# Channel mixer of a hybrid decoder block: two plain pairs of weight tiles instead of three ahead of the seven-product pairs

## The diff under test

`NSTD`, the number of plain pairs in the first half, goes from 3 to 2, so blocks 4 and 5 take the seven-product form. The eight `norm_u` steps are given out over four plain blocks, two after each, where before they stood behind the first five of six (2, 1, 2, 1, 2).

```diff
-        NSTD = 3
+        NSTD = 2
         NBLK = NF
@@
-            KK = {0: (0, 1), 1: (2,), 2: (3, 4), 3: (5,), 4: (6, 7), 5: ()}
+            KK = {0: (0, 1), 1: (2, 3), 2: (4, 5), 3: (6, 7)}
             for hf in range(2):
                 for blk in range(NBLK):
```

## What the kernel has to compute

```python
D_MODEL, SEQ, D_FF = 2048, 2048, 5632
h = h + jnp.concatenate([ya, yd], axis=-1) @ w_out[i]
# ---- SwiGLU channel mixer ----
u2 = rms_norm(h, g_ffn[i])
h = h + (jax.nn.silu(u2 @ w_gate[i]) * (u2 @ w_up[i])) @ w_down[i]
```

## Where the time went without the edit

| what | value |
|---|---|
| median time | 3186.61 us |
| lowest time | 3183.88 us |
| profiled execution: its own time | 3181.45 us |
| profiled execution: span of the slowest core (core 6) | 3179.9 us |
| TensorE busy (matmul) | 3054.3 us, 96% |
| VectorE busy | 1550.0 us, 49% |
| share of the chain that ended last: TensorE, L790 and L832 | 31% and 18% |
| loads from hbuf, 1205 to 1320 us: 512 KB each, median from issue to landing | 8.9 us |
| granted TensorE clock, 1210 to 1360 us | 1.00 |
| granted TensorE clock, 56 to 64 us, where TensorE was busy 4.47 of 8 us | 0.62 |

### One profiled run, no edit

How to read it: one execution, slowest core, us unless ns; L and a number is a source line. 1 busy time by engine, 2 the same in 40 slices (tenths; PEclk the granted TensorE clock), 3 DMA queues, 4 the chain that set the end, 5 groups by cost and what they waited for, 6 DMA issues and landing times.

```text
span 3179.9 us, 49061 instructions; the slowest of 8 cores (3164.2 to 3179.9 us)
## 1 busy us (share of the span) xinstructions
PE 3054.3 (96%) x17100; PEld 1522.1 (48%) x17100; DVE 1550.0 (49%) x2431; ACT 1066.2 (34%) x1904; POOL 677.6 (21%) x604
## 2 busy tenths in 40 slices
PE   5888899999989999999999999999999999999998
PEld 2445566666555444444444444444444444444443
DVE  6777555555553115766665222156666640002454
ACT  4676666666674222122222011022222211112111
POOL 4512200000001330122222111122222221211333
PEclk9999999999999999999999999999999999999999
DMA  7321211110333787545454788745454457777652
GB/s 208 97 56 38 43 22 35 22 35 7 74 116 100 193 202 189 103 86 92 81 93 79 172 170 178 154 97 93 82 92 85 88 105 141 149 154 157 206 162 100
DMA packets 86367, 346.23 MB, mean 109 GB/s; under 512 B 9104, under 2 KB 17552, under 8 KB 70128
## 3 DMA queue, kind: packets, MB, share of 16 engines
q0 software_dynamic: 28768, 177.68, 32.7%
q1 hardware_dynamic: 57360, 165.42, 15.8%
HBM read 455.72 MB, written 64.49 MB: 164 GB/s over the span
## 4 chain that ended last, share of the span: by engine, by line
PE 87%; DVE 5%; issue 3%; DMA 2%; ACT 2%; SPq 1%; DVEq 0%; POOL 0%; ACTq 0%; POOLq 0%
PE psall L790 31%; PE psall L832 18%; PE psall L603 7%; PE psall L738 7%; PE psall L852 6%; PE psall L688 4%; PE psall L669 3%; PE psall L623 3%; PE psall L770 3%; DMA arena<-xT 1%; DVE arena L1094 1%; PE psall L870 1%; DMA arena<-w_down 1%; DVE arena L1141 1%; PE psall L612 1%
## 5 line engine op out<-in xcount | busy, mean ns | idle before, releaser
L790 PE MATMUL psall<-arena 128*128 128x512 bf16 x4592 | 993.1, 379 | 4.5 <-DVE arena L1244 4.5
L790 PEld LDWEIGHTS psall<-arena 128*128 128x128 bf16 x4592 | 449.6, 98 | 547.8 <-issue 7.5
L832 PE MATMUL psall<-arena 128*128 128x512 bf16 x2816 | 610.0, 380 | 3.9 <-DMA arena<-w_down 3.9
L603 PE MATMUL psall<-arena 128*128 128x512 bf16 x1600 | 482.7, 383 | 10.2 <-DVE arena L1094 8.6
L832 PEld LDWEIGHTS psall<-arena 128*128 128x128 bf16 x2816 | 275.9, 98 | 337.6 <-issue 6.5
L987 ACT ACTIVATE arena<-psall 128x512 f32<-128x512 f32 x246 | 146.9, 597 | 669.6 <-PE psall L790 666.0
L942 ACT ACTIVATE arena<-psall 128x512 bf16<-128x512 f32 (+3 forms) x640 | 320.4, 534 | 133.7 <-PE psall L673 64.3
L1333 DVE TENSOR_TENSOR arena<-psall,arena 128x512 f32<-128x512 f32 x64 | 41.3, 686 | 519.6 <-PE psall L832 519.6
L852 PE MATMUL psall<-arena 128*128 128x512 bf16 x1024 | 228.7, 382 | 3.9 <-DMA arena<-vbuf 3.9
L688 PE MATMUL psall<-arena 128*128 128x129 bf16 x2176 | 226.9, 221 | 1.9 <-DVE arena L1166 0.6
L669 PE MATMUL psall<-arena 128*128 128x512 bf16 (+3 forms) x640 | 223.2, 350 | 4.0 <-ACT arena L942 2.2
(11 more groups left out here) (164 smaller groups left out, 3246.1 us busy)
## 6 DMA issues: line engine op xcount, KB each, us to landing
arena<-hbuf SPq DMA_DIRECT2D x96, 512.0 KB, 9.2
arena<-w_gate POOLq DMA_DIRECT2D x44, 1024.0 KB, 8.1
arena<-w_up POOLq DMA_DIRECT2D x44, 1024.0 KB, 8.1
arena<-w_down POOLq DMA_DIRECT2D x64, 704.0 KB, 8.3
hbuf<-arena SPq DMA_DIRECT2D x64, 512.0 KB, 8.1
arena<-w_in POOLq DMA_DIRECT2D x17, 1024.0 KB, 8.5
arena<-xT SPq DMA_DIRECT2D x16, 1024.0 KB, 9.3
arena<-xT SPq DMA_DIRECT2D x32, 512.0 KB, 6.3
```

Of the source, the lines that this page charges most:

```text
L603: mm = pe.matmul(ps[b], lhsT=wB[wi % 3][:, k, c0:c0 + 128], rhs=uT[:, k, tc * 512:tc * 512 + 512], start=k == 0, stop=k == 15)
L790: mm = pe.matmul(ps[bank], lhsT=weights[:, k0 + k, c0:c0 + 128], rhs=u[:, k, :], start=first and k == 0, stop=done and k == 7, skip_group_ ...
L832: mm = pe.matmul(ps[bb[t]], lhsT=wd[q % 3][:, f % 22, :], rhs=aT[:, f, t * 512:t * 512 + 512], start=f == 0, stop=f == NF - 1)
```

## Expected

The prediction took TensorE to bound the kernel: 14.5 us of wait less 3.5 us saved gives 11 us, plus 1 to 3 us for loads and 0 to 3 us for the clock, about 13 us more: 3199 us, range 3193 to 3206.

## Timing with the edit

The kernel now needs 0.71% more time.

The changed kernel took 3210.71 us (median; lowest 3205.64 us) against 3186.61 us before. The ratio is 1.0071, 95% interval 1.0053 to 1.0089, so about 23 us slower (0.0071 x 3187). The profiled execution took 3205.64 us, its slowest core (now core 0) 3204.1 us.

A forecast was written before the change was run, and what follows sets the result against it.

The forecast's parts named there:

- Direction and mechanism: TensorE's wait ahead of the first seven-product block outweighs the saved matmuls: about 13 us longer, within 2% at 0.97.
- The saving: On TensorE, two blocks of 56 instead of 64 matmuls take out 16 at about 0.22 us: 3.5 us saved.
- VectorE's chain: Before the first seven-product block: steps, results and weight sums take some 54.5 us, ending near 1285; TensorE waits about 14.5 us.
- The loads of h: Norm steps on VectorE: loads issued when the step two earlier ends land late, lengthening the wait by 1 to 3 us.
- The clock: Behind TensorE's gap the granted clock, which read 0.62 at about half-time work, may drop: 0 to 3 us.
- The way to the other side: Later slack takes up TensorE's wait, or the norm steps end in time; only the saving stays, 3183 us.

## Review

### Why the prediction was wrong

- **Direction and mechanism: right.** The forecast was that 16 fewer matmuls save 3.5 us, and that the first seven-product block waits much longer than that for the eight norm steps on VectorE, so that the kernel gets slower. Measured: 23 us slower (3210.71 against 3186.61 us, ratio 1.0071, interval 1.0053 to 1.0089), within 2%, as forecast. The forecast was 3199 us, at most 3206.
- **The saving: right.** A plain block takes 13.8 us and a seven-product block 12.1 us: 3.4 us for the two.
- **VectorE's chain: right.** It was summed from steps of 4.5 us, results and weight sums to a wait of 14.5 us. TensorE's wait less VectorE's waits for loads is 14.2 to 14.8 us on the eight cores, and with four weight blocks loaded only to a sixteenth the whole wait was 14.5 to 14.9 us. It is the order of the work as much as its amount: with four of the five sums of each step left out, 10.8 us of work in all, the wait was still 9.5 to 9.9 us on the six cores whose loads came in time, because the last two steps stand behind the fourth block's results.
- **The loads of h: the step that failed.** Each norm step reads two loads of h of 512 KB. The prediction granted 1 to 3 us in all for loads that land after their step is due; they cost 10.8 us on the slowest core of the profiled execution, 5.5 to 12.6 us over the cores. It priced one step, the fifth, by setting 8.9 us, the median landing of a load on the slowest core before, against 7.5 us from issue to use. The fifth step was late by 3.2 us, near the allowance, but the two before it and the one behind it were late by 0.3, 2.6 and 4.7 us, for which the sum had nothing. The term that was too small is the landing: a step waits for the later of its two loads, and for two of these steps that load took 15.3 and 16.2 us. The 1 to 3 us themselves came from a second slip, since the time from issue to use was under-counted: the loads go out when the four reads of the step two earlier are done and not when that step ends, and where no load came late, with four weight blocks loaded only to a sixteenth, the fifth step began 9.3 us after its loads were issued, so loads of 8.9 us would hardly have been late at all.
- **What the trace before already showed.** Single loads took up to 12.3 us there on the slowest core, and on core 3 VectorE already waited 4.5 us for loads of h. The DMA engines were nearly full in parts of the stretch (share 0.97 from 1240 to 1250 us and from 1260 to 1280 us on the slowest core, 0.75 from 1250 to 1260 us). With the steps closer together a late load has less time until it is due, and the loads took longer as well: their median landing over the cores was 6.8 to 10.3 us before and 10.1 to 13.3 us after.
- **What makes them late.** With four weight blocks cut to a sixteenth of their loads, the waits for h vanished (0.2 us on one core, none on seven), and the median landing was 5.1 to 8.7 us. With two more buffers, so that four steps' loads were issued at once, five cores lost all or nearly all of their load wait, while three kept 9.2 to 12.5 us of it, and the kernel still took 3209.58 us, 20.9 us above the kernel before as timed beside it. So the loads lack bandwidth, which the weight loads take, more than early issue. Why some cores moved 179 to 209 GB/s and others 219 to 230 GB/s with DMA engines as busy stays open, and so does whether the limit lies in the engines or in the memory behind them.
- **The clock: inside its allowance.** The prediction allowed 0 to 3 us for a clock drop behind the gap. The granted clock fell to 0.50 in TensorE's pause, still read 0.50 from 1297 to 1299 us, when work was back, and 1.00 from 1301 us; the first block behind the pause took 2.2 us longer. The Trainium skill describes in "TensorE: Matmul & The Clock Gate", section "Part 1: The HAM clock gate (the "warmup" mystery)", a gate that is throttled by default and opened by activity, with half rate and full rate as its states; the trace shows these two, 0.50 in the pause and 1.00 with steady matmuls, though not which of them is the default.
- **The way to the other side** (later slack takes up the wait, or the steps end in time, and 3183 us remain) did not come about. Packing the steps while keeping the third plain pair cost nothing that shows (ratio 0.9993, interval 0.9978 to 1.0008), since there the sixth block ended after the last step although VectorE had waited 9.3 us for loads on one core. With the pair gone, nothing covers the wait.

The main cause of the measured slowdown: the third plain pair was the cover for a norm that VectorE could not finish within four blocks. Without it TensorE stood 25.0 us, 14.2 us by VectorE's order of work and 10.8 us by loads of h that the weight loads on their way at the same time made late, and the clock took 2.2 us more, against 3.4 us saved.

### What to carry to other kernels

Work that looks dearer per block may be the cover for preparation that must end first: before shortening it, lay out the preparing engine's program order in full, with every result that stands between the steps, and compare its end with the new start. When the same loads are asked for in less time, look at the DMA share of that stretch; if it is near 1, price what must arrive in it, all queues together, and not the median landing time of one load, and see on every core whether a wait for such loads is there already. A gap of TensorE costs more than its length, here 2.2 us of low clock behind 25 us.

### What was not expected of the hardware

Fully busy DMA engines (share 0.98 and 0.99 from 1240 to 1271 us) moved 209 GB/s on one core and 230 GB/s on another in the same execution. With four steps' loads issued at once, the median landing of a 512 KB load rose to 25.2 us on the first of these cores, so deeper prefetch there mostly lengthened the queue. A busy share near 1 is no rate: on the kernel before, the engines of core 6 read 1.02 at 317 GB/s from 12 to 16 us and 0.97 at 168 GB/s from 1270 to 1280 us.
